# One-column activations ahead of the waits of exponentials and square roots on ScalarE

**Trace summary.** One profiled execution on the slowest core, in us unless ns is written; L12 is line 12 of the kernel. 1 busy time (PEld: TensorE's weight loads), 2 busy tenths in 40 slices (PEclk: granted clock), 3 DMA queues, 4 the chain that ended last, 5 costly groups with the idle time before them and its releaser, 6 DMA issues.

```text
span 3321.6 us, 40463 instructions
## 1 busy us (share of the span) xinstructions
PE 3275.0 (99%) x15402; PEld 2578.3 (78%) x15402; DVE 1605.5 (48%) x2703; ACT 1297.5 (39%) x1976; POOL 1568.9 (47%) x1224
## 2 busy tenths in 40 slices
PE   9999999999999999999999999999999999999999
PEld 7788778787778767668888888887766788878887
DVE  4566433637533788545554321137865446442020
ACT  4333643333463322544445322322245444542231
POOL 4554344545334543234462555646322445537473
PEclk9999999999999999999999999999999999999999
DMA  4323225322223524222452433333321235333332
GB/s 155 98 86 95 77 86 162 101 92 94 91 72 109 179 70 137 64 67 74 135 182 72 147 108 97 106 132 113 99 86 61 80 98 187 116 116 127 96 95 95
DMA packets 127546, 353.40 MB, mean 106 GB/s; under 512 B 16622, under 2 KB 17198, under 8 KB 127352
## 3 DMA queue, kind: packets, MB, share of 16 engines
q1 hardware_dynamic: 127352, 350.82, 33.3%
HBM read 316.02 MB, written 25.30 MB: 103 GB/s over the span
## 4 chain that ended last, share of the span: by engine, by line
PE 93%; DVE 4%; ACT 2%; issue 1%; POOL 0%; DMA 0%; SPq 0%; DVEq 0%; ACTq 0%
PE B L905 27%; PE B L906 27%; PE B L907 27%; PE B L951 2%; PE B L1050 2%; PE B L1077 1%; PE B L1096 1%; PE B L1138 1%; PE B L1127 1%; PE B L1146 1%; PE B L1021 1%; PE B L1012 1%; POOL WSP L1643 0%; PE B L1132 0%; ACT WSP L1277 0%
## 5 line engine op out<-in xcount | busy, mean ns | idle before, releaser
L1643 POOL TENSOR_TENSOR WSP<-WRAW,WSP 128x512 fp32r<-128x512 f32 x1036 | 1359.8, 1333 | 1543.2 <-ACT WSP L1277 1542.3
L905 PE MATMUL B<-H,WSP 128*128 128x512 f32 x2496 | 994.2, 398 | 11.0 <-DVE WSP L1729 8.1
L907 PE MATMUL B<-H,WSP 128*128 128x512 f32 x2496 | 973.1, 390 | 0.0
L906 PE MATMUL B<-H,WSP 128*128 128x512 f32 x2496 | 972.8, 390 | 0.0
L1277 ACT ACTIVATE WSP<-WRAW 128x1024 fp32r<-128x1024 f32 (+1 forms) x567 | 555.5, 984 | 674.6 <-PE B L907 537.3
L905 PEld LDWEIGHTS B<-H,WSP 128*128 128x128 f32 x2496 | 469.3, 188 | 133.5 <-issue 26.1
L906 PEld LDWEIGHTS B<-H,WSP 128*128 128x128 f32 x2496 | 469.5, 188 | 100.3 <-issue 6.9
L907 PEld LDWEIGHTS B<-H,WSP 128*128 128x128 f32 x2496 | 469.1, 188 | 99.4
L1726 DVE TENSOR_TENSOR B<-B,RN 128x512 f32<-128x512 f32 x194 | 134.9, 697 | 413.2 <-PE B L907 396.1
L905 PE MATMUL B<-YM,WSP 128*128 128x512 f32 x512 | 199.4, 389 | 0.0
L907 PE MATMUL B<-YM,WSP 128*128 128x512 f32 x512 | 199.2, 389 | 0.0
(11 more groups left out here) (451 smaller groups left out, 4885.6 us busy)
## 6 DMA issues: line engine op xcount, KB each, us to landing
WRAW<-in_wb SPq DMA_DIRECT2D x318, 512.0 KB, 3.6
WRAW<-in_wa SPq DMA_DIRECT2D x153, 512.0 KB, 3.7
WRAW<-in_wa SPq DMA_DIRECT2D x50, 256.0 KB, 2.6
WRAW<-in_wb SPq DMA_DIRECT2D x48, 256.0 KB, 2.8
parked<-HYT SPq DMA_DIRECT2D x24, 256.0 KB, 2.2
QA<-RXA SPq DMA_DIRECT2D x64, 64.0 KB, 2.0
xs<-PA SPq DMA_DIRECT2D x16, 256.0 KB, 4.4
WIN<-in_win SPq DMA_DIRECT2D x16, 256.0 KB, 4.0
```

The lines of the kernel that those rows point to most:

```text
L905: e.matmul(o, L[0], R[0], start=first, stop=False)
L906: e.matmul(o, L[0], R[1], start=False, stop=False)
L907: return e.matmul(o, L[1], R[0], start=False, stop=last)
L1643: x = e.tensor_tensor(WSP[:, i % NSP, 1, c:c + CUT], WRAW[:, i % NRAW, c:c + CUT], WSP[:, i % NSP, 0, c:c + CUT].bitcast(fp32), ALU.subtract)
```

**Old kernel.**

| what | value |
|---|---|
| median of 3 runs | 3320.7 us (3319.97 to 3325.59) |
| profiled execution: own time / span | 3323.35 us / 3321.6 us |
| mean granted TensorE clock | 0.995 |
| TensorE busy | 3275.0 us (99%) |
| ScalarE busy | 1297.5 us (39%) |
| TensorE busy in 1320 to 1480 us (attention of the second block, layer 1) | 150.19 of 160 us |
| the same in 2420 to 2570 us (layer 2) | 140.10 of 150 us |
| TensorE busy in 1770 to 1830 us (cross-attention, layer 1) | 56.38 of 60 us |
| the same in 2880 to 2930 us (layer 2) | 46.80 of 50 us |
| TensorE busy in 180 to 480 and 720 to 1020 us (sparse attention) | 298.86 and 297.82 of 300 us |
| TensorE waiting for VectorE's PTB L2050, and for ScalarE's PB L1451 at L951 | 4.1 us in 4 waits, 3.8 us in 3 |
| TensorE waiting for ScalarE's PA L1462 at L951 | 2.8 us in 3 waits |

**Reference program.**

```
def rms_norm(x, g):                       # a square root per token or per head
    return x * rsqrt(mean(x * x) + EPS) * g

first_block:   h = rms_norm(x); p = h @ w_in          # per layer
               y_b = sparse attention: rms_norm of q and k per head, rope,
                     scores of the chosen keys, softmax, @ v, * silu(agate)
               g = sigmoid(mgate); x += (g0*y_a + g1*y_b + g2*y_c) @ w_o
second_block:  y_a = attention: rms_norm of q and k per head, rope, softmax, @ v
               y_b = long convolution (sines in its filter network)
               y_c = gated linear attention: exp of scans, rms_norm of the output * silu(og)
               h += mixed @ w_out
               h += cross-attention: rms_norm of q and k per head, softmax over 256 slots
               h += square(relu(rms_norm(h) @ w1)) @ w2
```

**Modification.** ScalarE's function keeps a note of the function whose table it takes to be loaded. Ahead of the waits of the square root in `fac`/`facmm` and `gnorm`, and of the exponentials in `sc` and `xsc`, it issues a one-column activation of that function on a constant, unless the note already names it. Silu, tanh and the square roots in `qss` and `xqss` only update the note.

```diff
+            table = [None]
+
+            def load_table(func):
+
+                if table[0] is not func:
+                    e.activation(EPSC[:, 1:2], EPSC[:, 0:1], func).then_inc(*act_done.up(("table", act_done.n)))
+                    table[0] = func
+
             def silu(u, o, *tag):
 
+                table[0] = ACT.Silu
                 w.wait_ge(dve_done, ("scaled", u.pj))
...
             def sigmoid(u, o, *tag):
 
+                table[0] = None if table[0] is ACT.Silu else ACT.Exp
                 w.wait_ge(dve_done, ("scaled", u.pj))
...
+                    load_table(ACT.Sqrt)
                     w.wait_ge(mm_done, ("facmm", n))
...
                     n = 16 if ab == "a" else 8
+                    table[0] = ACT.Sqrt
                     e.activation(SM[:, 4 + c % 2, 0:n], pj(u)[:, 0:n], ACT.Sqrt, scale=1.0 / 64, bias=eps).then_inc(
...
                     m = SM[:, 6 + i, :]
+                    load_table(ACT.Exp)
                     w.wait_ge(dve_done, ("neg", ab, l, c, i))
...
                 elif k == "gnorm":
+                    load_table(ACT.Sqrt)
                     w.wait_ge(dve_done, ("gsum", *a, 1))
...
                 elif k == "xqss":
                     l, hd = a
+                    table[0] = ACT.Sqrt
                     w.wait_ge(mm_done, (k, *a))
...
                     m = SM[:, 6 + hd % 2, :]
+                    load_table(ACT.Exp)
                     w.wait_ge(dve_done, ("xneg", l, hd))
```

**Forecast.** The prediction took TensorE to bound the kernel; some 4 us from the cross-attention, about 1.2 from the gated attention, 1 and under 1 from the other attentions made about 6 us off: 3315 us, range 3310 to 3320.5 (8 in 10).

**After the run.** The edit hardly moved the run time (-0.22%).

The changed kernel takes 3316.44 us (median of 12 runs, 3309.41 to 3321.03) against 3323.32 us for the kernel before in the same comparison: a ratio of 0.9978, with a 95% interval of 0.997 to 0.9986, that is 4.7 to 10 us less. The profiled execution took 3318.99 us with a span of 3317.2 us, 4.4 us under the one before; its mean granted clock is again 0.995.

The account below looks back on a forecast made before the run.

Parts of the forecast that it names:

- TensorE bounds the kernel: Whole kernel: TensorE busy 3275.0 of 3321.6 us, so at most about 47 us can return, only where its waits end on ScalarE.
- The cross-attention gives some 4 us: Cross-attention, two layers: hiding the second load on the chain gives about 1.3 us, the first 0.5 to 0.9.
- The gated attention's square root gives 1.2 us: Gated attention: one late square root precedes a TensorE wait of 1.6 us; hiding its load gives about 1.2 us.
- The attentions on scores give 1 us and under 1 us: Second block's two attentions: 1 us, as the chain runs through VectorE's maxima; sparse attention: less than 1 us.
- The added operations fall into idle time: ScalarE: the added one-column operations, about 0.2 us each, were to fall into its idle time.
- The sum of about 6 us: Whole kernel: all places together were to take about 6 us off.
- The forecast of 3315 us: Whole kernel: predicted time after the change, with 3310 to 3320.5 us holding it 8 times in 10.
- A change within 0.2%: Whole kernel: time within 0.2% of before, chance 0.54.
- a gain over 0.2%: Whole kernel: faster by over 0.2%, chance 0.42; slower by over 0.2% had 0.04.

**Why the prediction was right in its sum and wrong in two of its terms.**

The main cause is the cross-attention of the two layers: with the early operation there alone the kernel took 3317.28 us against 3324.37 us (ratio 0.9981, 0.9972 to 0.9989), as much as the whole change gives (0.9978, 0.997 to 0.9986). With it in the attention scores alone (1.0005) or in the norms alone (1.0003) no gain shows, and with all the operations issued behind the waits instead of ahead none either (0.9997). So what counts is that a load of 1283 ns runs while ScalarE waits, and only where TensorE waits behind it.

- *TensorE bounds the kernel, and only its waits that end on ScalarE can give time back.* Held. 37 loads are now issued ahead of a wait, with 46.3 us of idle time ahead of the three main groups of them before, and TensorE gained at four: two heads in each of two layers.
- *The cross-attention gives some 4 us: 1.3 us a layer from the last head, 0.5 to 0.9 us from the third.* Right in place and size. With one head at a time the trace moved by 1.34 and 0.61 us, 1.95 us a layer, 3.9 us in all. ScalarE works in order: the copies to YX, for which TensorE waits, stand behind the last head's exponentials, and the squares for XSQ behind the third head's. The chain of the kernel before holds one more load at the third head, that of a square root (1.28 us from 1791.44 us in layer 1), which the change leaves where it is; no run moved it.
- *The gated attention's square root gives 1.2 us.* This step failed: no gain shows, and TensorE's wait there is as long as before. The prediction took TensorE's wait of 1.6 us behind that place, and the idle time ahead of two loads of that line, to belong together. They do not: in the instance that TensorE waits for, ScalarE is busy with 3.30 us of copies up to the load, before as after, and the wait is 1.7 us after. The term was too large besides: VectorE, which passes the result on, waits only 0.84 us for this square root. The times of the kernel with the early square roots alone (interval 0.9994 to 1.0013) would still leave up to 2.0 us; it is the unchanged wait that shows it. At the place where the load was issued there was no idle time to hide it in.
- *The attentions on scores give 1 us and under 1 us.* Nothing that the runs can tell from zero (the interval of 0.9996 to 1.0014 leaves at most 1.3 us). In the instance that was followed, TensorE's wait ends on a later exponential, which has no load in front of it and waits 2.42 us for VectorE's maximum before and 2.28 us with the loads early.
- *The added operations fall into idle time.* Held in the sum: 39 of them, 7.9 us of ScalarE, of which those behind the copies just named come on top; with all of them behind the waits, where they can only cost, the time is that of the kernel before, and the wait for YX is 0.1 us longer.
- Not in the sum: the clock. When TensorE had waited 1.8 us for YX, the granted clock fell to the lower level behind it in 7 of 10 cross-attentions traced, and where the change had cut that wait to 0.5 us in 0 of 6. One fall cost 1.08 us (from the end of that wait to the same product 5.38 us in layer 2 of the kernel before, 4.30 us in layer 1 without the fall; over the seven falls it is 1.0 to 1.5 us), so an estimate from these rows is 0.7 x 2 x 1.08 = 1.5 us on top of 3.9 us. The lists of runs agree: the 35 runs of the kernel before have a mean clock of 0.9954, the 12 with the early operation in the cross-attention alone 0.9962. Within those 35, 0.001 of clock goes with 2.7 us, so of the 6.2 us between the two means (3323.7 and 3317.6 us) about 2 us go with the clock, and about 4 us are left for the waits.

The sum of about 6 us is thus what came (6.9 us between the medians), but by two errors that cancel: some 3 us of it were put on places where no gain shows, and the falls of the clock were left out. That these came out alike is luck. The forecast of 3315 us was reckoned from 3320.7 us, the median of 3 runs of the kernel before; 12 runs gave 3323.32 us, so that the gain came out 0.9 us larger than forecast and the time 1.4 us longer. A change within 0.2% was held a little likelier (0.54) than a gain over 0.2% (0.42); with 0.22% measured and an interval of 0.14 to 0.3%, which of the two it is stays undecided.

For the price of a load, the Trainium skill's page "ScalarE: Activation LUTs", in "What ACT_TABLE_LOAD costs", has about 1283 ns for the load and about 1380 ns more for a drain, some 2.66 us for each switch of set. The trace agrees on the first (1283 ns in every load) and shows no such drain: a load that follows copies ending at 1613.78 us begins at 1613.79 us, another begins at 1794.95 us and its exponential at 1796.25 us, and hiding one gave back 1.34 us. The measurement decides: what there is to hide here is 1.3 us.

Open: what decides, at one and the same wait, whether the clock falls; and why some executions lose some 5 us from 900 to 920 us, as that of the changed kernel did (5.0 us). An execution of a kernel that up to 1790 us issues the same instructions as the kernel before lost 5.1 us there too, so it is not the work of the change.

**What to carry to other kernels.**

Here a table load was moved ahead of a wait by a one-column activation of the next function, at 203 ns of ScalarE's time, but it paid only where the engine that bounds the kernel waited for something queued behind that activation, on an engine that would otherwise have sat idle. To price it, take for each instance the bounding engine's wait, follow it back to the load, and look at what the loading engine does just before: idle time can take the load, a queue of copies cannot, and a wait ahead of those copies would need the operation to be issued there. A total of idle time over a line mixes instances, and one pair of traces mixes in falls of the clock; the parts timed one by one, and the same products compared within one stretch, tell them apart.

**What the runs showed of the hardware that was not expected.**

- A wait of TensorE of only 1.8 us, in a stream that is otherwise dense, was followed by a fall of the granted clock from 2.4 to 1.2 GHz in 7 of 10 cases; waits of 0.5 us in the same stretch were not, in 6 cases. A fall made the wait dearer by 1.0 to 1.5 us here.
- The run-to-run spread of one kernel goes with the clock: among 12 runs of the kernel after, three at a mean clock of 0.998 took 3310.7 us on average, four at 0.995 took 3318.7 us.
